# Chunked RWKV-7 recurrence: joined half-row products, and the inverse and its transpose each updated by a product

**Trace summary.** The page is one execution under the profiler, slowest core; times in us unless marked ns, Lnnn a source line. Parts: engine busy times, 40 slices in busy tenths (PEclk is TensorE's granted clock), DMA queues, the critical chain, the costliest instruction groups (busy, mean ns, idle before and its releaser), DMA issues. The chain is left out here.

```text
span 2642.6 us, 38861 instructions
## 1 busy us (share of the span) xinstructions
PE 2387.9 (90%) x13209; PEld 1816.9 (69%) x13209; DVE 1520.2 (58%) x2389; ACT 1134.2 (43%) x1696; POOL 228.2 (9%) x248
## 2 busy tenths in 40 slices
PE   7998999999979999969997899389999999999928
PEld 3446999996358888834655544378988898898813
DVE  6653555554344442231017772388998999899832
ACT  7301222222024442101003671178888888888810
POOL 0002333340000000010000000200000000000020
PEclk9999999999789999979998899589999999999959
DMA  3110000002012222222232000299999999999741
GB/s 148 64 64 0 1 0 0 0 0 119 0 64 95 95 97 95 79 95 97 87 106 78 1 1 0 79 367 352 365 352 352 351 368 338 361 360 363 280 151 64
DMA packets 97886, 389.20 MB, mean 147 GB/s; under 512 B 11489, under 2 KB 12001, under 8 KB 93665
## 3 DMA queue, kind: packets, MB, share of 16 engines
q1 hardware_dynamic: 91904, 367.95, 38.0%
q0 software_dynamic: 5920, 20.46, 2.1%
HBM read 374.20 MB, written 12.07 MB: 146 GB/s over the span
## 5 line engine op out<-in xcount | busy, mean ns | idle before, releaser
L2011 DVE TENSOR_TENSOR moe_lo<-moe_raw,moe_hi 128x1024 fp32r<-128x1024 f32 x506 | 605.6, 1222 | 85.9 <-ACT moe_hi L1965 83.6
L1965 ACT ACTIVATE moe_hi<-moe_raw 128x1024 fp32r<-128x1024 f32 x506 | 532.6, 1059 | 126.4 <-PE bank L1956 64.6
L1938 PE MATMUL bank<-moe_hi,moe_gh 128*128 128x256 f32 x1320 | 377.0, 286 | 24.2 <-DVE moe_h L2020 16.1
L1939 PE MATMUL bank<-moe_lo,moe_gh 128*128 128x256 f32 x1320 | 372.4, 282 | 0.0
L1940 PE MATMUL bank<-moe_hi,moe_gl 128*128 128x256 f32 x1320 | 372.0, 282 | 0.0
L1938 PEld LDWEIGHTS bank<-moe_hi,moe_gh 128*128 128x128 f32 x1320 | 250.2, 190 | 30.9 <-DVE moe_h L2020 21.9
L1939 PEld LDWEIGHTS bank<-moe_lo,moe_gh 128*128 128x128 f32 x1320 | 250.3, 190 | 0.6
L1940 PEld LDWEIGHTS bank<-moe_hi,moe_gl 128*128 128x128 f32 x1320 | 250.3, 190 | 0.0
L1000 DVE TENSOR_TENSOR ffn_lo<-ffn_raw,ffn_hi 128x1024 fp32r<-128x1024 f32 x66 | 80.9, 1226 | 206.7 <-ACT ffn_hi L971 206.7
L461 PE MATMUL bank<-slot_a 128*128 128x128 f32 (+1 forms) x1216 | 161.6, 278 | 0.0
L971 ACT ACTIVATE ffn_hi<-ffn_raw 128x1024 fp32r<-128x1024 f32 x66 | 70.0, 1061 | 194.2 <-PE bank L947 104.6
(11 more groups left out here) (326 smaller groups left out, 4113.9 us busy)
## 6 DMA issues: line engine op xcount, KB each, us to landing
moe_raw<-in_m_up SPq DMA_DIRECT2D x341, 512.0 KB, 5.9
moe_raw<-in_m_down SPq DMA_DIRECT2D x165, 512.0 KB, 6.4
ffn_raw<-in_w_up SPq DMA_DIRECT2D x44, 512.0 KB, 3.5
slot_a<-in_w_rkv SPq DMA_DIRECT2D x6, 2048.0 KB, 8.0
ffn_raw<-in_w_down SPq DMA_DIRECT2D x22, 512.0 KB, 3.4
rows_y<-moe_y POOLq DMA_DIRECT2D x15, 512.0 KB, 6.9
slot_b<-in_w_kv SPq DMA_DIRECT2D x6, 1024.0 KB, 4.8
slot_a<-in_w_o_a SPq DMA_DIRECT2D x2, 2048.0 KB, 10.8
```

The costliest lines, as they stand in the source:

```text
L1938: pe.matmul(out, gh[:, cols], wh[:, w], start=first, stop=False)
L1939: pe.matmul(out, gh[:, cols], wl[:, w], start=False, stop=False)
L1965: act.activation(hi[u % RING][:, :], raw[u % RING][:, :], ACT.Copy).then_inc(s["hi"], 1)
L2011: dve.tensor_tensor(lo[u % RING][:, :], raw[u % RING][:, :], f32(hi[u % RING][:, :]), ALU.subtract).then_inc(s["lo"], 1)
```

**Old kernel.**

| | before |
|---|---|
| median of 3 runs | 2648.06 us (2646.6 to 2648.7) |
| the profiled execution | 2644.26 us, span 2642.6 us |
| TensorE busy, whole span | 2387.9 us (90%) |
| VectorE, ScalarE, GpSimd busy, whole span | 1520.2, 1134.2, 228.2 us |
| stretch 400 to 470 us (recurrence): TensorE busy | 69.09 of 70.00 us, 598 instructions, granted clock 1.00 |
| the same stretch: VectorE, ScalarE, GpSimd busy | 39.40, 18.03, 19.75 us |
| products of L484 (once in each chunk and set): first and last start | 240.3 and 588.2 us |
| last chunk: first mask on VectorE (L575) | starts at 582.69 us, 0.68 us |
| last chunk: masks L582 and L586 of set 0 | 0.68 and 0.67 us |

**Reference program.**

```python
def step(S, inp):
    r_t, k_t, v_t, d_t, kk_t, a_t = inp
    sk = jnp.einsum('bhij,bhj->bhi', S, kk_t)
    S = (S * d_t[:, :, None, :] - sk[..., :, None] * (kk_t * a_t)[:, :, None, :]
         + v_t[..., :, None] * k_t[:, :, None, :])
    return S, jnp.einsum('bhij,bhj->bhi', S, r_t)

S0 = jnp.zeros((B, H, N, N), jnp.float32)
seq = tuple(jnp.moveaxis(z, 1, 0) for z in (r, k, v, decay, kk, a))
_, out = lax.scan(step, S0, seq)
```

**Patch.** The arrays bet and kap stand together in one tile BK (bet in the diagonal blocks, kap in the others), alp and rho together in AR; eight products over 64 rows in each set give what three groups of products gave, into two banks. One transpose group turns BK in place of two. V's transposes move behind the products of the first level. At each level, Y is updated by a product P' Y that VectorE subtracts, in place of the transpose of X. ScalarE builds BK and AR for the next chunk after the second level; VectorE and GpSimd build fewer tiles. Masks are applied to halves of 64 partitions.

```diff
-    names = ["bdA", "bdB", "bdK", "bdV", "N", "AK", "RM", "btok", "ktok", "vtok", "X", "Y", "Pm", "ST"]
+    names = ["bdA", "BK", "AR", "bdV", "N", "AK", "RM", "btok", "ktok", "vtok", "X", "Y", "Pm", "ST"]
...
             with pe.Fori(0, NCH) as c:
                 for g in both:
-                    n, s = 2 * c + g + 1, B[g]
-                    rc = lambda q, g=g: rho[:, GRP * g + q, ds(c * CH, CH)]
-                    pe.wait_ge(S["built_dve"], 8 * c + 4 * g + 4 + 1)
+                    s = B[g]
+                    pe.wait_ge(S["built_act"], 12 * c + 6 * g + 6 + 1)
                     pe.wait_ge(S["out"], 2 * c + 1)
-                    four(bk[g][0], lambda q: s["bdB"][:, q, :], lambda q: s["bdA"][:, q, :], S["ab"])
-                    pe.wait_ge(S["built_pool"], 8 * c + 4 * g + 4 + 1)
                     pe.wait_ge(S["sum"], 2 * c + 1)
-                    four(bk[g][1], lambda q: s["bdK"][:, q, :], lambda q: s["bdA"][:, q, :], S["ak"])
+                    for q in range(GRP):
+                        for e in range(2):
+                            last = pe.matmul(bk[g][e][:, q, :], s["BK"][part[e], q, :], s["AR"][part[e], q, :],
+                                             start=True, stop=True)
+                            if q == GRP - 1:
+                                last.then_inc(S[f"st{e}"], 1)
+                    pe.wait_ge(S["u_sb"], 2 * c + 1)
+                    turn(bk[g][3], s["BK"], S["ts"])
+                for g in both:
                     pe.wait_ge(S["w_sb"], 2 * c + 1)
-                    rm = k.bank[4 * g + 2][:, :].rearrange("p (q c) -> p q c", c=CH)
-                    for i, b in enumerate(("bdB", "bdK")):
-                        for q in range(GRP):
-                            last = pe.matmul(rm[:, GRP * i + q, :], s[b][:, q, :], rc(q), start=True, stop=True)
-                    last.then_inc(S["rm"], 1)
-                for g in both:
-                    n, s = 2 * c + g + 1, B[g]
-                    pe.wait_ge(S["u_sb"], 2 * c + 1)
-                    turn(bk[g][3], s["bdB"], S["tb"])
-                    pe.wait_ge(S["nmask"], n + 1)
-                    turn(bk[g][0], s["bdK"], S["tk"])
-                    pe.wait_ge(S["kmask"], n + 1)
-                    turn(bk[g][1], s["bdV"], S["tv"])
-                for g in both:
-                    n, s = 2 * c + g + 1, B[g]
-                    pe.wait_ge(S["y1"], n + 1)
-                    pe.wait_ge(S["rmask"], n + 1)
-                    turn(bk[g][2], s["Y"], S["ty"])
+                    pe.wait_ge(S["y1"], 2 * c + g + 1 + 1)
+                    turn(bk[g][2], B[g]["Y"], S["ty"])
                 for l in range(LEVELS):
                     for g in both:
                         s = B[g]
                         m = 2 * c + g + 1
                         if l == 0:
                             pe.wait_ge(S["x1"], m + 1)
-                            pe.wait_ge(S["btok"], m + 1)
+                            pe.wait_ge(S["btok"], 4 * c + 2 * g + 2 + 1)
+                            pe.wait_ge(S["ktok"], 4 * c + 2 * g + 2 + 1)
                         else:
                             pe.wait_ge(S["x"], 8 * c + 2 * (l - 1) + g + 1 + 1)
                         pe.wait_ge(S["levels"], 10 * c + 5 * g + l + 1 + 1)
                         four(bk[g][3], lambda q: s[f"lev{l + 1}"][:, q, :], lambda q: s["X"][:, q, :], S["p"])
-                        if l > 0:
-                            turn(bk[g][1], B[g]["X"], S["yt"])
+                    if l == 0:
+                        for g in both:
+                            pe.wait_ge(S["built_pool"], 4 * c + 2 * g + 2 + 1)
+                            turn(bk[g][2], B[g]["bdV"], S["tv"])
                     for g in both:
                         s = B[g]
                         m = 2 * c + g + 1
                         pe.wait_ge(S["p_sb"], 10 * c + 2 * l + g + 1 + 1)
                         if l == 0:
-                            pe.wait_ge(S["ktok"], m + 1)
-                            pe.wait_ge(S["vtok"], m + 1)
+                            pe.wait_ge(S["kmask"], 4 * c + 2 * g + 2 + 1)
+                            pe.wait_ge(S["rmask"], 8 * c + 4 * g + 4 + 1)
                         else:
                             pe.wait_ge(S["y"], 10 * c + 2 * (l - 1) + g + 1 + 1)
                         if l < LEVELS - 1:
                             four(bk[g][0], lambda q: s["Y"][:, q, :], lambda q: s["Pm"][:, q, :], S["xp"])
-                        else:
-                            four(bk[g][1], lambda q: s["Pm"][:, q, :], lambda q: s["Y"][:, q, :], S["py"])
+                        four(bk[g][1], lambda q: s["Pm"][:, q, :], lambda q: s["Y"][:, q, :], S["py"])
                 for g in both:
                     n, s = 2 * c + g + 1, B[g]
                     pe.wait_ge(S["zero_state"], 2 + 1)
                     pe.wait_ge(S["state"], 2 * c + 1)
+                    pe.wait_ge(S["built_dve"], 4 * c + 2 * g + 2 + 1)
+                    pe.wait_ge(S["vtok"], n + 1)
                     four(bk[g][2], lambda q: s["bdA"][:, q, :], lambda q: s["ST"][:, q, :], S["w"],
                          add=[(lambda q: s["AK"][:, q, :], lambda q: s["vtok"][:, q, :])])
                 for g in both:
...
             def build(c):
                 for g in both:
                     dve.wait_ge(S["w"], 2 * c + 1)
-                    spread(dve, B[g]["bdB"], bet, g, c, S["built_dve"])
-                    spread(dve, B[g]["bdA"], alp, g, c, S["built_dve"])
+                    spread(dve, B[g]["bdA"], alp, g, c, S["built_dve"], False)
             def chunk(c, more):
                 for g in both:
                     n, s = 2 * c + g + 1, B[g]
-                    dve.wait_ge(S["ab"], n + 1)
                     dve.wait_ge(S["levels"], 10 * c + 1)
-                    dve.tensor_tensor(s["N"], bk[g][0], strict, ALU.mult).then_inc(S["nmask"], 1)
-                    dve.wait_ge(S["nmask"], n + 1)
+                    for e in both:
+                        dve.wait_ge(S[f"st{e}"], n + 1)
+                        dve.tensor_tensor(half(s["N"], e, e), half(bk[g][e], e, 0), low(strict, e, e),
+                                          ALU.mult).then_inc(S["nmask"], 1)
+                    dve.wait_ge(S["nmask"], 4 * c + 2 * g + 2 + 1)
                     dve.wait_ge(S["u"], 2 * c + 1)
                     dve.tensor_tensor(s["Y"], s["N"], lev[0], ALU.mult).then_inc(S["first"], 1)
                     dve.wait_ge(S["first"], n + 1)
                     dve.tensor_tensor(s["Y"], idn, s["Y"], ALU.subtract).then_inc(S["y1"], 1)
-                    dve.wait_ge(S["ak"], n + 1)
-                    dve.tensor_tensor(s["AK"], bk[g][1], strict, ALU.mult).then_inc(S["kmask"], 1)
-                    dve.wait_ge(S["rm"], n + 1)
+                for g in both:
+                    s = B[g]
+                    rmv = s["RM"].rearrange("p q c -> p (q c)").rearrange("p (i q c) -> p i q c", i=2, c=CH)
+                    incl = lambda e: k.c("incl")[part[e], :].rearrange("p (q c) -> p q c", q=1).to_broadcast([64, GRP, CH])
                     dve.wait_ge(S["o"], 2 * c + 1)
-                    flat = lambda x: x.rearrange("p q c -> p (q c)").rearrange("p (r c) -> p r c", c=CH)
-                    dve.tensor_tensor(flat(s["RM"]), flat(bk[g][2]), incl, ALU.mult).then_inc(S["rmask"], 1)
+                    for e in both:
+                        dve.tensor_tensor(half(s["AK"], 1 - e, e), half(bk[g][e], 1 - e, 0), low(strict, 1 - e, 1 - e),
+                                          ALU.mult).then_inc(S["kmask"], 1)
+                        for i in both:
+                            at = e if i == 0 else 1 - e
+                            dve.tensor_tensor(rmv[part[at], i, :, :], half(bk[g][e], at, 1), incl(at),
+                                              ALU.mult).then_inc(S["rmask"], 1)
                 for l in range(LEVELS):
-                    if l > 0:
-                        for g in both:
-                            dve.wait_ge(S["yt"], 8 * c + 2 * (l - 1) + g + 1 + 1)
-                            dve.tensor_copy(B[g]["Y"], bk[g][1]).then_inc(S["y"], 1)
                     for g in both:
                         s = B[g]
                         if l < LEVELS - 1:
@@ -598,10 +596,12 @@
                             else:
                                 dve.wait_ge(S["x"], 8 * c + 2 * (l - 1) + g + 1 + 1)
                             dve.tensor_tensor(s["X"], s["X"], bk[g][0], ALU.subtract).then_inc(S["x"], 1)
+                        dve.wait_ge(S["py"], 10 * c + 2 * l + g + 1 + 1)
+                        if l == 0:
+                            dve.wait_ge(S["y1"], 2 * c + g + 1 + 1)
                         else:
-                            dve.wait_ge(S["py"], 2 * c + g + 1 + 1)
                             dve.wait_ge(S["y"], 10 * c + 2 * (l - 1) + g + 1 + 1)
-                            dve.tensor_tensor(s["Y"], s["Y"], bk[g][1], ALU.subtract).then_inc(S["y"], 1)
```

(66 more changed lines are left out.)

**Forecast.** TensorE was taken to bound the loop; 2.4 - 0.9 + 2.7 - 1.5 = +2.7 us a chunk, or +2.1 with some overlap of the halves, gave +17 us over eight chunks: 2665 us, range 2651 to 2677.

**Outcome.** Run time went up by 1.5%.

| | before | after |
|---|---|---|
| median | 2647.33 us (2646.26 to 2648.7, 4 runs) | 2688.11 us (2686.3 to 2690.46, 4 runs) |
| ratio, 95% interval | | 1.0154 (1.0137 to 1.0172) |
| span of the profiled execution | 2642.6 us | 2688.7 us |
| one chunk, by the starts of the same product in the loop | 49.0 us | 54.8 us |
| TensorE busy, 400 to 470 us | 69.09 us, clock 1.00 | 59.03 us, clock 0.86 |

The change costs 40.8 us, clearly outside the forecast range of 2651 to 2677. The forecast read a chunk before as 49.2 us; from one L484 start to the next (485.08 and 534.08 us) it is 49.0. Eight chunks with 5.8 us more each would make 46 us, but the first and the last lose less: SyncE issues its first transfer behind the recurrence at 674.64 us, and before at 631.85, which is 42.8 us.

What follows compares the result with a forecast made beforehand.

Steps and rivals of the forecast that it cites:

- The levels: In each chunk's five levels, products for Y replace transposes of X: +2.7, +2.4 and -0.9 us a chunk.
- level 1: First level of a chunk: gains two groups of products and V's two transposes, +2.7 us.
- levels 2 to 4: Middle levels: two groups of transposes become products, +0.9 us each, some 0.1 hidden in waits, +2.4 us in all.
- level 5: Last level of a chunk: loses two transposes, -0.9 us.
- The front, up to the first level product: Chunk start to first level product: less TensorE work, VectorE's chain limits; that product starts at 591.6 instead of 593.06, -1.5 us.
- the halves overlap: Joined half-row products in the front: if they overlap, VectorE's chain starts about 0.5 us earlier; sum +2.1 us a chunk.
- ends last: In the front, VectorE's chain finishes after TensorE's work; second set's first inverse ready near 590.9 us, against 590.49.
- 3 us of new idle time a chunk: In the front, TensorE's own work falls about 0.8 us a chunk; about 3 us of new idle time is lost.
- The strongest way out: Half-row products overlap fully and VectorE keeps up with TensorE: 2 us less a chunk, 2633 us; chance of faster 0.10.

**Why the prediction missed: right way, less than half the size.**

**The main cause.** The change costs 40.8 us in 2647, where about 17 were forecast, and two causes carry it. (The front of a chunk is its part from the first product to the first level product.) The new levels, which update both forms of the inverse by products, cost 24 us: with them alone in the old kernel the time was 2670.3 us. The new front, joined half-row products and fewer transposes, cost 17 us where it should have gained: alone it took 2663.7 us. It has less work for TensorE, but what is left waits: TensorE was idle 2.7 us before the transpose of set 1's first inverse, then 0.9 to 1.9 us for a matrix of GpSimd, and around that wait it ran at the 1.2 GHz level of its clock. With both of these costs removed, the whole change took 2659.6 us, 28.6 us less.

**The levels: right.** The forecast took four products at 0.89 us and four transposes at 0.44 us, and put +2.7, +2.4 and -0.9 us a chunk on level 1, levels 2 to 4 and level 5. A test of the levels alone measured +24 us, 3.0 a chunk; the forecast's terms without V's two transposes, which only move, say 3.3. In the changed kernel levels 2 to 4 came out at 16.4 us against 14.1. The Trainium skill, in Perfetto Trace Analysis, section Transposes, advises a transpose over a standard product for a logical transposition. Here the product is an update that gives the transposed inverse, and its price agrees with that advice: 0.89 us a group in float32, against 0.44 us for the transposes.

**The front, up to the first level product: the gain was sized too small.** It was forecast at 1.5 us a chunk, or 0.5 us more if the halves overlap (which makes a sum of +2.2, not the +2.1 written), and came out at 2.7. The joined products took 1.1 us for sixteen instructions, against 1.8 for sixteen full ones, so the first mask started 2.0 us after TensorE was free and not 3.1. The Trainium skill, TensorEngine Tiling, section Key Properties, says that tiles of the array can load weights and multiply in parallel; these products alternate between the two halves of the partitions, and the 1.1 us agree with some overlap.

**Level 1: the step that failed.** The forecast added only TensorE's work, +2.7 us; it measured +6.9. The statement that VectorE's chain "ends last" left out GpSimd's chain beside it. From its start behind the first mask to the first masked matrix of set 1, GpSimd needs 9.3 us before and after (583.63 to about 592.9, and 567.06 to about 576.3), because it makes set 0's five matrices first. In the old kernel set 1's first product started at 594.05 us, 1.1 us behind that. The new front would bring TensorE there at about 574.0 at the full clock (0.9 us behind 573.13), 2.3 us ahead of it. With GpSimd taking the sets in turn the wait vanished and the change took 2666.4 us instead of 2688.1: this wait and what it kept low of the clock were worth 22 us, half of the loss. TensorE's records of the changed kernel put only 10.0 us on the wait itself, as products at the low clock stand in its place; with the idle time filled by useless transposes they put 16.7 us on it, and taking the sets in turn was again worth 22 us (2681.1 to 2659.6).

**The clock: not in the forecast at all.** It named 3 us of new idle time a chunk and priced it as idle time only, so this term stood at nothing. The granted clock, 1.00 in the middle of the old loop, fell to 0.50 from about 574 to 580 us, after 9 us in which TensorE was busy 4.5; one product group and two groups of transposes then took twice as long, about 1.8 us in that chunk. In four of the six chunks between the first and the last it fell half a microsecond sooner, and set 0's first level product took 1.9 us as well. The Trainium skill, TensorE: Matmul & The Clock Gate, section "Part 1: The HAM clock gate", has the array at 1.2 or 2.4 GHz by how busy it was recently; the trace agrees. With GpSimd in turn, adding 3.1 us of useless transposes a chunk in the idle time made the kernel 7 us faster (2666.4 to 2659.6 us), with the clock at 1.00 from 290 to 610 us. That is the clock's net price once the wait is gone, 0.9 us a chunk by the medians; by the two traces a chunk fell from 52.0 to 50.8 us, 1.2 us. How much of the 22 us of the wait was in truth low clock, no run separates exactly.

**What is left.** With both costs removed the kernel takes 2659.6 us, +13 us on before; the same sums say +10 (8 x (-2.7 + 2.7 + 2.3 - 1.0)). The strongest way out, a time of 2633 us, supposed that TensorE's smaller work would show in full; it never did. Even with the clock and GpSimd mended, the front took 9.3 us (541.11 to 550.38), and TensorE waited for VectorE three times in it (0.87, 0.29 and 0.48 us) although useless work filled most of the gaps.

**What to carry to other kernels.**

When work is taken from a stretch that the busiest engine filled, list every chain that starts with it and how far ahead of its consumer each was: here GpSimd's was only 1.1 us ahead, and a front 2.7 us shorter ran into it. Price idle time on TensorE twice, as waiting and as the lower clock of the work behind it; and read a wait that stands behind slow work as too short, since here 10.0 us on record became 16.7 with the clock up. A transpose of float32 blocks at half the price of a product is not to be replaced by a product on the engine that bounds the loop, even where the product looks more direct.

**What the runs showed of the hardware.**

- Useless work can pay: 3.1 us of repeated transposes a chunk, in place of idle time, made the kernel 7 us faster (2666.4 to 2659.6 us) by holding the granted clock at 1.00.
- Transposes kept the clock up here: in the kernel with GpSimd's sets in turn and the repeats, TensorE ran almost nothing but float32 transposes for the 5.6 us before 550.38 us (12 + 24 + 4 instructions), and the clock stayed at 1.00; without the repeats it fell to 0.50. The Trainium skill, TensorE: Matmul & The Clock Gate, section "Part 4: PE-mode transpose", says that the full clock does not engage in transpose mode, which does not count as busy in the same way. For these float32 transposes, which had to hold the full clock and not to reach it, the measurement differs, and it decides.
- The length of a low-clock stretch differs from chunk to chunk at equal work: with GpSimd in turn, level 1 took 7.3 us in one chunk and 8.7 in the next.
- Sixteen instructions over 64 rows, alternating between the halves, took 1.1 us against 1.8 for sixteen over 128 rows.
